# An encoder layer with pool mixer, window attention and product-key experts: weight splits in pairs beside the gate softmax, and another order of the last projection groups

### Which function is being tuned?

```python
z = h @ w_in[i]                                   # h: LN(x), 512 tokens x 1024
y_pool = _pool_mixer(z[..., :s_q], pool_w[i], pool_scale[i])
y_attn = _window_attention(z[..., s_q:s_k], z[..., s_k:s_v], z[..., s_v:], attn_sinks[i])
mix = jnp.concatenate([y_pool, y_attn], axis=-1) @ w_o[i]
h = _layer_norm(DEEPNORM_ALPHA * h + mix, ln1_g[i], ln1_b[i])
ffn = _peer(h, peer_wq[i], peer_subkeys[i], peer_u[i], peer_v[i])
gate = jax.nn.sigmoid(h @ ple_gate_w[i] + ple_gate_b[i])
ple = gate * (p[i] @ ple_w[i])
h = _layer_norm(DEEPNORM_ALPHA * h + ffn + ple, ln2_g[i], ln2_b[i])

# _peer: top 16 of 128 keys on each of two sides, top 16 of their sums, per head (8 heads)
cs, ci = lax.top_k(comb, K)
g = jax.nn.softmax(cs, axis=-1).astype(h.dtype)
a = jnp.einsum('td,thkd->thk', xb, u_tab[eb])     # 16384 experts, 1024 wide
w = gb * jax.nn.gelu(a, approximate=False)
out = jnp.einsum('thk,thkd->td', w, v_tab[eb])
```

### What was edited?

Two places change. In the output projection the last groups take token tile 1 before token tile 3, and the instruction that releases the tile's slot moves to the new last group. On VectorE the eight splits of the softmax stretch become four splits of two tiles each, by a helper that the kernel before already uses in the next stage, and the first of them moves from ahead of the gate softmax to behind it. A pair waits until ScalarE has written the high half of its second tile, and releases both tiles at once. The second pair stands ahead of the products with the sigmoid of token tiles 0 and 1, the third ahead of those of 2 and 3, the fourth behind the additions.

```diff
--- before.py
+++ after.py
@@ -760,7 +760,7 @@
                         mm = nc.tensor.matmul(bank[:, 2 * tt + h, :], mixT[:, a, k, tt * P:(tt + 1) * P],
                                               cut[:, t.slot, b, h * HALF:(h + 1) * HALF],
                                               start=(k == 0 and step == 0), stop=False)
-                if tt == 1:
+                if tt == TT - 1:
                     mm.then_inc(tile_used, 1)
 
             attend(5)
@@ -773,7 +773,7 @@
             mix(1, 0)
             attend(7)
             pool_product(3, 8)
-            for tt in (3, 1):
+            for tt in (1, 3):
                 for k in range(2):
                     mix(k, tt)
 
@@ -1590,38 +1590,33 @@
                 gate_t = ple_gate[:, 2 * tt:2 * tt + 2, :].rearrange("p a n -> p (a n)")
                 nc.vector.tensor_tensor(gate_t, gate_t, gate_b_row[:], ALU.add).then_inc(gate_biased, 1)
 
-            softmax_tiles = [Tile(T_U + U_TOPK + SPLIT_AHEAD + j) for j in range(U_SOFTMAX)]
             add_gate_b(0)
             add_gate_b(1)
-            dve.wait_ge(lo_cut, POOL_FIRST + POOL_TILES)
-            split_lo(softmax_tiles[0])
-            split_lo(softmax_tiles[1])
             dve.wait_ge(gate_exp, 1)
             own.link(nc.vector.tensor_reduce(e_sum, e_view, AX.X, ALU.add))
             own.link(nc.vector.reciprocal(e_inv, e_sum))
             nc.vector.tensor_tensor(e_view, e_view, e_inv.unsqueeze(2).to_broadcast([P, TT * HEADS, K]),
                                     ALU.mult).then_inc(gates_done, 1)
+            softmax_pairs = [Tile(T_U + U_TOPK + SPLIT_AHEAD + j) for j in range(0, U_SOFTMAX, 2)]
+            dve.wait_ge(lo_cut, POOL_FIRST + POOL_TILES)
+            split_lo_pair(softmax_pairs[0])
             add_gate_b(2)
-            split_lo(softmax_tiles[2])
             add_gate_b(3)
-            split_lo(softmax_tiles[3])
             for tt in range(TT):
-                if tt == 2:
-                    split_lo(softmax_tiles[4])
-                    split_lo(softmax_tiles[5])
+                if tt % 2 == 0:
+                    split_lo_pair(softmax_pairs[1 + tt // 2])
                 dve.wait_ge(gate_sig, tt + 1)
                 nc.vector.scalar_tensor_tensor(out=ple_gate[:, 2 * tt:2 * tt + 2, :],
                                                in0=ple_sb[:, 2 * tt:2 * tt + 2, :], scalar=1 / ALPHA,
                                                in1=ple_gate[:, 2 * tt:2 * tt + 2, :], op0=ALU.mult,
                                                op1=ALU.mult).then_inc(gated, 1)
-            split_lo(softmax_tiles[6])
             dve.wait_ge(gated, TT)
             for tt in range(ND):
                 nc.vector.tensor_tensor(hn[:, tt, :], hn[:, tt, :],
                                         ple_gate[:, 2 * tt:2 * tt + 2, :].rearrange("p a n -> p (a n)"),
                                         ALU.add).then_inc(ple_added, 1)
             dve.wait_ge(ple_added, ND)
-            split_lo(softmax_tiles[7])
+            split_lo_pair(softmax_pairs[3])
 
             dve.wait_ge(rows_turned, 3)
             nc.vector.tensor_scalar(rows[:, 2, :], bank[:, 2, 0:TD], S_G, None, ALU.mult).then_inc(rows_hi, 1)
```

### What does the profiler show before the change?

The page is one execution under the profiler, slowest core; times in us unless marked ns, Lnnn a source line. Parts: engine busy times, 40 slices in busy tenths (PEclk is TensorE's granted clock), DMA queues, the critical chain, the costliest instruction groups (busy, mean ns, idle before and its releaser), DMA issues.

```text
span 1351.4 us, 23162 instructions
## 1 busy us (share of the span) xinstructions
PE 1324.1 (98%) x7689; PEld 717.6 (53%) x7689; DVE 1159.8 (86%) x2287; ACT 657.4 (49%) x927; POOL 576.4 (43%) x344
## 2 busy tenths in 40 slices
PE   6999999999999999999999999999999999999996
PEld 3554555546666666666655555555544444444443
DVE  8665579999988999999778888899898889888887
ACT  5552554546667677676543433333434334333332
POOL 2640233435543543444336666665663333322102
PEclk9999999999999999999999999999999999999999
DMA  7222222326666999999999999999999999999961
GB/s 294 95 79 94 79 94 78 110 78 191 181 197 214 393 381 364 365 367 380 392 339 362 355 365 361 356 401 369 369 358 383 390 392 388 384 389 371 350 203 71
DMA packets 148796, 384.51 MB, mean 285 GB/s; under 512 B 11776, under 2 KB 71424, under 8 KB 146560
## 3 DMA queue, kind: packets, MB, share of 16 engines
q1 hardware_dynamic: 111872, 249.54, 52.5%
q0 software_dynamic: 36864, 134.23, 25.4%
HBM read 340.74 MB, written 42.99 MB: 284 GB/s over the span
## 4 chain that ended last, share of the span: by engine, by line
PE 94%; DVE 2%; DMA 1%; ACT 1%; issue 1%; DVEq 0%; SPq 0%; ACTq 0%
PE bank L639 37%; PE bank L627 16%; PE bank L629 16%; PE bank L628 16%; PE bank L656 2%; PE bank L854 2%; PE bank L856 2%; PE bank L803 1%; PE bank L581 1%; DMA area<-gelu_scratch 1%; PE bank L760 1%; PE bank L701 1%; PE bank L679 1%; DVE ple_gate L1733 1%; PE bank L602 0%
## 5 line engine op out<-in xcount | busy, mean ns | idle before, releaser
L639 PE MATMUL bank<-cut,area 128*128 128x512 f16 x2280 | 498.8, 379 | 2.1 <-DVE cut L1289 2.1
L627 PE MATMUL bank<-hT,cut 128*128 128x384 f16 (+1 forms) x1232 | 412.8, 335 | 2.6 <-DVE hT L1413 2.0
L628 PE MATMUL bank<-hT,cut 128*128 128x384 f16 (+1 forms) x1232 | 412.7, 335 | 0.0
L629 PE MATMUL bank<-hT,cut 128*128 128x384 f16 (+1 forms) x1232 | 412.7, 335 | 0.0
L639 PEld LDWEIGHTS bank<-cut,area 128*128 128x128 f16 x2280 | 222.9, 98 | 267.5 <-DVE cut L1289 3.1
L924 ACT ACTIVATE cut<-raw 128x1024 f16<-128x1024 f32 x250 | 260.0, 1053 | 205.5 <-PE bank L639 125.5
L1289 DVE SCALAR_TENSOR_TENSOR cut<-raw,cut 128x1024 f16<-128x1024 f32 x202 | 252.9, 1253 | 63.1 <-ACT cut L924 61.9
L1140 ACT ACTIVATE gelu_out<-bank 128x384 f32<-128x384 f32 x120 | 59.0, 491 | 253.0 <-PE bank L629 253.0
L627 PEld LDWEIGHTS bank<-hT,cut 128*128 128x128 f16 x1232 | 120.5, 98 | 95.4 <-DVE hT L1413 4.0
L629 PEld LDWEIGHTS bank<-hT,cut 128*128 128x128 f16 x1232 | 120.5, 98 | 90.7
L563 POOL DMA_INDIRECT ple_sb<-u_rows_dram,expert_id x64 | 109.0, 1702 | 138.9 <-DVE dots_now L1640 98.5
(11 more groups left out here) (182 smaller groups left out, 1521.3 us busy)
## 6 DMA issues: line engine op xcount, KB each, us to landing
raw<-tiles_dram SPq DMA_DIRECT2D x298, 512.0 KB, 6.6
gates_scratch<-area SPq DMA_DIRECT2D x12, 2048.0 KB, 11.4
area<-gates_scratch SPq DMA_DIRECT2D x32, 768.0 KB, 9.5
gelu_scratch<-gelu_out SPq DMA_DIRECT2D x80, 192.0 KB, 4.7
area<-gelu_scratch SPq DMA_DIRECT2D x20, 768.0 KB, 11.3
norm_rows<-norms_dram SPq DMA_DIRECT2D x3, 1024.0 KB, 5.7
hn<-x_dram SPq DMA_DIRECT2D x4, 512.0 KB, 4.6
out_dram<-hn SPq DMA_DIRECT2D x3, 512.0 KB, 2.6
```

The source lines that it names most:

```text
L627: nc.tensor.matmul(dst, w[0], hT[:, 0, k, 0:width], start=(k == 0), stop=False)
L628: nc.tensor.matmul(dst, w[0], hT[:, 1, k, 0:width], start=False, stop=False)
L629: last = nc.tensor.matmul(dst, w[1], hT[:, 0, k, 0:width], start=False, stop=(k == KD - 1))
L639: mm = nc.tensor.matmul(bank[:, 2 * tt + h, :], lhs(a)[:, tt * P:(tt + 1) * P], cut[:, t.slot, b, h * HALF:(h + 1) * HALF], start=(first a ...
```

### What were the times without the change?

| | before |
|---|---|
| median of 3 runs | 1353.9 us (1353.3 to 1355.33) |
| profiled execution: its own time | 1353.3 us |
| profiled execution: span | 1351.4 us |
| TensorE matmuls | 1324.1 us busy, 98% |
| VectorE | 1159.8 us busy, 86% |
| ScalarE | 657.4 us busy, 49% |
| GpSimd | 576.4 us busy, 43% |
| granted TensorE clock | 0.998 |
| chain that ended last | PE 94%, DVE 2%, DMA 1%, ACT 1%, issue 1% |

### Did it help?

The kernel now needs 0.52% more time.

| | before | after |
|---|---|---|
| median of 6 runs of each | 1353.22 us (1352.73 to 1355.33) | 1360.46 us (1359.02 to 1362.63) |
| profiled execution: span | 1351.4 us | 1359.3 us |
| TensorE matmuls busy | 1324.1 us | 1326.6 us |
| VectorE busy | 1159.8 us | 1158.5 us |
| granted TensorE clock | 0.998 | 0.997 |

The ratio is 1.0052 (95% interval 1.0039 to 1.0064): the change costs 7.2 us, about half a per cent. That leaves 7.25 us.

The account below looks back on a forecast made before the run. TensorE was taken to set the end, busy for 98% of the span, with little later waiting to absorb delay. Terms 1.2 + 3.8 + 0.5 = 5.5 us took 1353.9 to 1359.4 us, range 1357.2 to 1361.4.

Parts of the forecast that it names:

- the place of the first split: Softmax of the gates: the first pair split, now behind the softmax, makes TensorE start near 403.3, 3.8 us lost.
- The projection order: Output projection: token tile 1 first waits for the fourth pool low part, so TensorE starts about 1.2 us later.
- The later pairs: Softmax stretch: the next two pairs wait for the second tile's high part, 0.25 us lost twice; the fourth has room.
- The rival: A later stage, bound by transfers or VectorE, takes up most of the delay: about 1355 us, no difference; same 0.07.

### Why was the prediction right, and where its sum was short?

The time was forecast at 1359.4 us, 5.5 us slower; it is 1360.46 us, 7.2 us slower (ratio 1.0052, 1.0039 to 1.0064). The direction, the two places and the mechanism of each loss were right; one term was missing from the sum. The forecast lies 1.06 us from the measured time, but its difference is 1.74 us short: it started from a median of 1353.9 us, and over six runs the kernel before has 1353.22 us. That the level came nearer than the difference is luck.

**The main cause is the place of the first split.** TensorE is busy for 98% of the span, and behind its current tile it wants the low half of the next. VectorE used to write that low half ahead of the softmax, in time in which it would otherwise have waited for the exponential; now it writes it behind the softmax. With only this pair put back ahead of the softmax, every other part of the change kept, the stretch of eight tiles takes 31.86 instead of 37.02 us (31.20 before), and the kernel takes 1355.81 us, 1.9 us above a median of 1353.91 us for the kernel before on the same chip. With the pair left behind the softmax but written as two single splits, the stretch still takes 35.95 us and the kernel 1360.26 us. So of the loss in the late place only 1.07 us is the width of the pair. The forecast had TensorE lose 3.8 us here; the first matmul behind the stall starts 3.78 us later than it would have.

**The projection order: forecast 1.2 us, measured 1.21.** The forecast let TensorE wait for the later of two operands of VectorE in place of the earlier. The wait of token tile 1 for the pool low part is 1.66 us where that of token tile 3 for the attention low part was 0.45 us. With this order alone the kernel was 1.0 us above the kernel before (ratio 1.001, 1.0001 to 1.002). The instruction that releases the weight tile's slot was moved too, but it is still behind the last of the same number of groups, so it can free the slot no earlier; no run moved it alone.

**The later pairs: forecast 0.5 us, measured 0.37.** A pair waits for the high half of its second tile, and that comes behind a gelu; two pairs come a little late.

**The term that the sum lacked: the clock, 1.67 us.** The forecast counted only the standing and took the tile behind it at full speed. But after TensorE had stood idle since 401.4, the granted clock was 0.57 over 405 to 409 us: the matmuls stood 0.32 us apart instead of 0.16 until 408.4, which is the lower of TensorE's two levels, 1.2 GHz instead of 2.4, and then 0.16 again. When the same wait was filled with 22 matmuls that nobody reads, the tile began as late, but the clock stayed at 1.00 and the tile took 1.67 us less. The Trainium skill, in "TensorE: Matmul & The Clock Gate", Part 1, says that the array's clock is gated by how busy TensorE has recently been, and is at 1.2 GHz when cold; by that rule the trace agrees, 0.57 behind the standing against 1.00 with it filled.

The sum as measured is 1.21 + 3.78 + 1.67 + 0.37 = 7.03 us; the medians differ by 7.24 us.

**The rival did not come about.** It was that a later stage, bound by transfers or by VectorE, takes up most of the delay, for about 1355 us. The delay was 7.69 us at the end of the softmax stretch and 7.81 us at the last products (0.65 us of it from the start of the profiled execution). TensorE had no wait at all listed between 440 and 1000 us, before or after, and behind that its waits were 2.1 and 2.2 us, so there was next to no slack in which to lose it.

**The saving was small and worth nothing.** A pair takes 2.28 us against 2.35 for two single ones back to back, which for four pairs makes about 0.3 us (an estimate from these two). VectorE's busy time fell by 1.3 us in all, from 1159.8 to 1158.5 us, but two kernels with the same four pairs, which differ only in the place of the first, are 0.5 us apart in it (1158.5 and 1159.0), so it cannot show a saving as small as this. In this stretch VectorE is not short of time but has it in the wrong place: it idled 5.08 us just ahead of the softmax.

### What carries over to other kernels?

When a follower engine writes operands for the engine that bounds the kernel, the place of a write can cost far more than merging saves (here 5.16 us against about 0.3): before moving one behind a wait, work out when the bounding engine wants it, and let it go first into the time in which the follower waits anyway. Merging two writes also makes the first wait for the inputs of the second, so count from the later input. When a change makes TensorE stand for microseconds, look at the granted clock behind the wait, and add what the first tile there loses to the lower one; here that was 1.67 us behind a wait of 3.61 us, and nothing behind one of 1.66 us.

### What was not expected of the hardware?

- What the clock costs did not grow with the wait. With the first pair written as two single splits behind the softmax TensorE waited for 2.53 us, the clock fell too, and the tile lost 1.69 us (5.80 against 4.11 us from start to gelu with the clock at 1.00), as much as behind the wait of 3.61 us. Behind the wait of 1.66 us in the projection the clock stayed at 1.00.
- The fall need not come with the first matmul: behind the wait of 2.53 us TensorE did six of them at the full spacing of 0.16 us, from 404.26 to 405.25, and only then slowed. What decides between the two cases no run here shows.
- The granted clock of the views does not show everything. At the start of the program TensorE waits for 11.4 us, and the views give 1.00 there, yet the first transposes behind it (L602, 128x128) took 0.42 us each in 11 to 15 us and 0.27 us in 16 to 18 us (medians). Both kernels begin so, with a wait of 10.8 us before; what held these transposes back no run here shows.
- In the profile's chain that ended last, TensorE's share fell from 94% to 63% of the span, although its busy time rose by 2.5 us and its waits by 5.4 us; the shares listed after add up to 70% only. With the first pair put back it was 94% again. So the share says nothing of the cost here; the waits and the distances between like instructions give the sum.
